# First expert's token list from counted ranks and one-hot products, the other fifteen sorted beside its products

## The chip, the cores and the metric

One NeuronCore of a Trainium2 chip runs the whole kernel. The metric is the device time of one execution in microseconds (us), as the median of several runs. TensorE is called PE, VectorE DVE, ScalarE ACT, GpSimd POOL and SyncE SP, as in the profile.

## The reference

Two layers over 512 latent tokens of width 1024. Layer 0 mixes tokens by multi-head latent attention, layer 1 by a short gated convolution; after each stands an expert-choice mixture of 16 experts, and it is there that the change acts. Every expert picks its own 64 tokens (`cap = 2 * 512 / 16`) by their gate:

```python
logits = jnp.einsum('bnd,de->ben', h, w_router, preferred_element_type=jnp.float32)
aff = jax.nn.softmax(logits, axis=1)
g, idx = lax.top_k(aff, cap)
xs = jax.vmap(lambda hb, ib: hb[ib])(h, idx)
a = jnp.einsum('becd,edf->becf', xs, w_gate)
u = jnp.einsum('becd,edf->becf', xs, w_up)
y = jnp.einsum('becf,efd->becd', jax.nn.silu(a) * u, w_down) * g[..., None].astype(h.dtype)
```

The rows of `y` are added back to the tokens that they came from. All weights are 1024 x 1024 in float32, so that one expert has three matrices of 4 MiB, and a layer's experts have 192 MiB.

## The kernel before

The program is written engine by engine; the order on each engine is that of its code, and semaphores order the engines against one another. A layer is a mixer, a router and the experts.

**Chunks.** An expert's weights are six chunks of 2048 KB (512 rows of a matrix): 0 and 1 of the gate matrix, 2 and 3 of up, 4 and 5 of down, numbered on through the experts (`n` = 6e + ...). Eleven slots hold chunks; `load_ring` (L508) on SP's queue loads chunk `RING[i]` into the slot of `RING[i - 11]` once PE has counted that one in `used`. The first ring chunks (`PIECES`) are loaded in parts as parts of their slots come free. One chunk of the first expert, `ASIDE` = 3 (the second half of up), has no slot: it lies in four pieces in tiles that are idle at that time (gate_mix, ada_part, pick with tok_ids, y_s with affT), loaded by `load_aside` (L516). PE waits for all five loads of it ahead of its first product (L1157). In layer 0, `load_ring` also reloads gate_mix with a bias of layer 1 once the chunk set aside was used (L510).

**Router.** While PE does the mixer's last product in tiles of 128 tokens, DVE makes the logits and gates of each tile (`router_part`, L1976), PE turns a tile's gates to 16 rows (`gates_T`, L1061), and DVE sorts: `best(n, r0, r1)` (L2022) does rounds of eight out of one half of the tokens, 256, for all 16 experts at once; eight rounds give the 64 best of a half. The two sorted halves are merged (L2088 to L2092), PE turns the lists to columns (L1130), and DVE writes `row_no`, `row_f` and `gate_e` for all experts (L2094 to L2097). The rounds of the first half stand between tiles; those of the second need the last tile. ACT scales each tile of 128 rows and stores it to DRAM (`store_xn`, L1506), 512 KB on ACT's own queue.

**Experts.** POOL waits for the four stores and for `slots_ready`, then gathers an expert's 64 rows (as 128 half rows) with an indirect DMA; PE turns them (`rows_T`, L1135), DVE modulates them into `xsT`, and PE runs `halves` (L1145) for gate, up and down, two chunks each:

```python
pool.wait_ge(xn_st0[L], 16 * XT // 2)
pool.wait_ge(xn_st1[L], 16 * XT // 2)
pool.wait_ge(slots_ready, L + 1)
for e in range(E):
    gather(e)
```

DVE's order in the first expert of layer 0 is: product of the two halves into `hid`, `modulate(1)` for the next expert, `take_gate_rows` (which waits for the bias that `load_ring` reloads), `pick_rows(0)`, the scaled output `y_s`. `keep_clock` (L1057) gives PE products that nobody reads while it would stand idle.

## Time and profile before

| | |
|---|---|
| median of 3 runs | 1559.65 us (1556.73, 1559.65, 1559.84) |
| span of the profiled execution | 1558.9 us, mean granted TensorE clock 0.992 |
| PE busy | 1481.5 us (95%), 6748 matmuls |
| DVE busy | 668.7 us (43%), 1147 instructions |
| ACT, POOL busy | 230.9 us (15%), 80.9 us (5%) |
| DMA | 504.96 MB, mean 324 GB/s |

The profiled execution's time is its span and what lies around it; the span is 0.75 us under the median. In the timeline a row is a group of equal instructions: its start, its length, engine, line, operation, what it writes and reads, its count, and in brackets how long the engine stood idle before it and what ended that. A landing is the time from the issue of a DMA until its last byte is counted.

### The profile page before, as it was taken

Reading aid. Unit: us, or ns where it says so; the run is one execution under the profiler, and the core shown is the slowest. Engines: PE = TensorE matmul, PEld = TensorE weight load, DVE = VectorE, ACT = ScalarE, POOL = GpSimd, SP = SyncE. Lnnn points to the kernel's source line nnn. Section 1 sums busy time; section 2 is a strip of 40 time slices with the busy share of each in tenths; the row PEclk is TensorE's granted clock in tenths of the full one; section 3 lists DMA queues with packets and bytes.
Section 4 is the critical chain, followed back from the end, with each engine's and each line's share of the span. In section 5 each row is a group of like instructions: output and inputs, shape, how many; then the busy total and the mean of one; then the engine's idle time right before and its main releaser. Section 6 shows DMA issues by size and latency. Waiting matters only on the chain.

```text
span 1558.9 us, 16161 instructions
## 1 busy us (share of the span) xinstructions
PE 1481.5 (95%) x6748; PEld 687.0 (44%) x6748; DVE 668.7 (43%) x1147; ACT 230.9 (15%) x416; POOL 80.9 (5%) x72
## 2 busy tenths in 40 slices
PE   7999999999899999999889999999899999998897
PEld 4555655554333333333222688854333333332232
DVE  2568777433723232322222778734423223232223
ACT  2134344333300000000000300014100000000000
POOL 0010010000000000000000033000000000000000
PEclk9999999999999999999999999999999999999999
DMA  9953221497699999999999913472899999999996
GB/s 322 380 179 126 87 76 54 178 381 331 237 364 425 428 425 428 426 428 427 425 429 427 387 72 111 162 276 113 307 414 427 427 426 427 426 427 427 427 427 292
DMA packets 70321, 504.96 MB, mean 324 GB/s; under 512 B 8319, under 2 KB 18782, under 8 KB 42346
## 3 DMA queue, kind: packets, MB, share of 16 engines
q1 hardware_dynamic: 66346, 490.83, 77.1%
q0 software_dynamic: 2752, 8.92, 1.6%
q10 hardware_dynamic: 1152, 4.19, 0.7%
q8 instruction: 54, 0.88, 0.2%
q14 instruction: 17, 0.14, 0.0%
HBM read 497.62 MB, written 6.29 MB: 323 GB/s over the span
## 4 chain that ended last, share of the span: by engine, by line
PE 72%; DMA 20%; DVE 6%; issue 1%; ACT 1%; SPq 1%; DVEq 0%; ACTq 0%; POOLq 0%
PE ps L1163 30%; DMA work<-in_exp_w_up_dram 12%; PE ps L1256 9%; PE ps L1010 7%; DMA ring<-in_exp_w_up_dram 6%; PE ps L1173 5%; PE ps L917 3%; PE ps L876 2%; PE ps L821 2%; PE ps L708 2%; PE ps L817 2%; PE ps L880 1%; PE ps L903 1%; PE ps L1208 1%; DMA ring<-in_ada_w_dram 1%; PE ps L1143 1%
## 5 line engine op out<-in xcount | busy, mean ns | idle before, releaser
L1163 PE MATMUL ps<-ring,small 128*64 128x512 f32 x1648 | 368.3, 595 | 16.0 <-DMA ring<-in_exp_w_gate_dram 11.2
L1163 PE MATMUL ps<-work,small 128*64 128x512 f32 x1392 | 312.0, 595 | 15.6 <-DMA work<-in_exp_w_gate_dram 12.0
L2142 DVE TENSOR_TENSOR work<-ps,work 128x1024 f32<-128x1024 f32 x120 | 141.3, 1219 | 309.4 <-PE ps L1173 309.4
L1163 PEld LDWEIGHTS ps<-ring,small 128*64 128x64 f32 x1648 | 115.0, 137 | 260.4 <-issue 227.3
L1163 PEld LDWEIGHTS ps<-work,small 128*64 128x64 f32 x1392 | 96.7, 137 | 222.6 <-issue 189.2
L1173 PE MATMUL ps<-small 64*128 64x512 f32 x480 | 127.4, 628 | 0.0
L2152 DVE TENSOR_TENSOR small<-small,ps 128x512 f32<-128x512 f32 x32 | 22.0, 687 | 175.3 <-issue 150.1
L1540 ACT ACTIVATE small<-ps 128x512 f32<-128x512 f32 x32 | 19.1, 598 | 505.8 <-PE ps L1163 505.8
L2331 POOL DMA_INDIRECT small<-xn_rows,row_no x32 | 31.1, 972 | 985.9 <-PE ps L1143 683.2
L2161 DVE SCALAR_TENSOR_TENSOR small<-ps,gate_e,gate_ffn 128x512 f32<-128x512 f32 x32 | 24.0, 750 | 129.0 <-PE ps L1163 129.0
L1544 ACT ACTIVATE small<-ps 128x512 f32<-128x512 f32 x32 | 19.1, 598 | 345.2 <-PE ps L1208 345.2
L1256 PE MATMUL ps<-ring 128*128 128x256 f32 x288 | 65.3, 380 | 0.6 <-DVE ring L2183 0.6
L1256 PE MATMUL ps<-ring,work 128*128 128x256 f32 x288 | 65.2, 379 | 0.0
L1010 PE MATMUL ps<-ring 128*128 128x512 f32 x128 | 59.4, 602 | 0.8 <-ACT ring L1428 0.8
L1010 PE MATMUL ps<-ring,work 128*128 128x512 f32 x128 | 59.4, 602 | 0.6 <-DVE work L2259 0.6
L1173 PEld LDWEIGHTS ps<-small 64*128 64x128 f32 x480 | 38.7, 185 | 47.1 <-issue 40.1
L1256 PEld LDWEIGHTS ps<-ring 128*128 128x128 f32 x288 | 54.4, 190 | 8.6 <-issue 1.2
L1256 PEld LDWEIGHTS ps<-ring,work 128*128 128x128 f32 x288 | 54.6, 190 | 7.8 <-DVE work L2232 0.5
L817 PE MATMUL ps<-work 128*128 128x512 f32 x96 | 45.3, 616 | 4.0 <-DVE work L1773 3.2
L876 PE MATMUL ps<-work 128*128 128x384 f32 x128 | 44.3, 489 | 0.6 <-issue 0.6
L1888 DVE TENSOR_REDUCE stat<-ps 128x1 f32<-128x768 f32 x32 | 30.5, 953 | 26.1 <-PE ps L880 26.1
L708 PE MATMUL ps<-ring 128*128 128x512 f32 x80 | 37.9, 607 | 0.0
(322 smaller groups left out, 1418.2 us busy)
## 6 DMA issues: line engine op xcount, KB each, us to landing
ring<-in_exp_w_down_dram SPq DMA_DIRECT2D x37, 2048.0 KB, 36.3
ring<-in_exp_w_up_dram SPq DMA_DIRECT2D x32, 2048.0 KB, 28.7
ring<-in_exp_w_gate_dram SPq DMA_DIRECT2D x31, 2048.0 KB, 36.6
work<-in_exp_w_gate_dram SPq DMA_DIRECT2D x29, 2048.0 KB, 32.3
work<-in_exp_w_up_dram SPq DMA_DIRECT2D x28, 2048.0 KB, 38.2
work<-in_exp_w_down_dram SPq DMA_DIRECT2D x27, 2048.0 KB, 31.4
ring<-in_ada_w_dram SPq DMA_DIRECT2D x34, 1024.0 KB, 8.2
ring<-in_ada_w_dram SPq DMA_DIRECT2D x4, 2048.0 KB, 8.0
```

The source lines that it names most:

```text
L708: last = mm(PS[:, c, :], w_in[:, m, c * P:(c + 1) * P], hT[:, m, CX:KEYS], start=m == 0, stop=m == KC - 1)
L817: last = mm(PS[:, b, :], kvlT[:, q, (s - XT) * P:(s - XT + 1) * P], w_kvb[:, q, n * BANK:(n + 1) * BANK], start=q == 0, stop=q == KVC - 1)
L821: last = mm(PS[:, b, 0:2 * QK], qlT[:, q, s * P:(s + 1) * P], w_qb[:, q, n * 2 * QK:(n + 1) * 2 * QK], start=q == 0, stop=q == QC - 1)
L876: mm(PS[:, 2 * j + h, 0:SCR], qT[:, j, t * P:(t + 1) * P], kT[:, j, h * SCR:(h + 1) * SCR], start=True, stop=False)
L917: last = mm(PS[:, 6, j * 2 * P:(j + 1) * 2 * P], kv[:, q, 256 * j + NOPE:256 * j + NOPE + VD], pT[j][:, q, m * 2 * P:(m + 1) * 2 * P], sta ...
L1010: last = mm(PS[:, 2 * (t % 2) + h, :], mixT[L][:, k, t * P:(t + 1) * P], w_out[L][h][:, k, :], start=k == 0, stop=k == KC - 1)
L1163: last = mm(PS[64 * h:64 * h + 64, bank, :], lhsT[:, m * P + 64 * j:m * P + 64 * j + 64], aside[m][h] if n == ASIDE else slot_rows[sl][:, ...
L1173: last = mm(PS[:, 4 + 2 * (t % 2) + h, :], pick[64 * h:64 * h + 64, t * P:(t + 1) * P], y_s[64 * h:64 * h + 64, :], start=True, stop=True)
L1256: ins = mm(PS[:, bank_of(u, q), 0:T // 2], left[:, k, :], right[:, k, :], start=k == 0, stop=k == KC // 2 - 1)
L1888: own.link(v.tensor_reduce(stat[:, 66 + j:67 + j], PS[:, 2 * j:2 * j + 2, 0:SCR], AX.XY, ALU.max))
L2142: v.tensor_tensor(row, PS[:, b:b + 2, :], row, ALU.add).then_inc(added[L], 1)
L2331: g.indirect_dma_start(out=xs, out_offset=None, in_=xn_half, in_offset=bass.IndirectOffsetOnAxis(ap=row_no[:, e:e + 1], axis=0)).then_inc( ...
```

## The change

For the first expert no list is sorted. A token's rank is the number of tokens with a larger gate (with an equal gate and a smaller number, for ties), counted on DVE by comparisons that add up their own results: PE spreads the gates of a tile over all partitions (a transpose of a broadcast column), and each tile is compared with each. Ranks compared with 0 to 63 give one-hot columns; eight small PE products of these with `aff` and a column of token numbers (column E of `aff`) give expert 0's rows and gates. `row_no[:, 0]` is ready first, and POOL's gather(0) waits for that alone beside the four stores. The sorting of the second half goes on for all experts after `modulate_first`, and PE turns the lists in the middle of expert 0's up product (`slots_turned`). gather(1), the rows' transposes and `modulate(1)` come later for it.

Since the lists occupy the tiles of the last piece of the chunk set aside until then, `ASIDE` becomes 4 (first half of down), and its last piece comes by two loads on ACT's queue, after the lists are turned. PE's wait for all five loads of that chunk is as it was.

The core of the diff:

```diff
-        ASIDE = 3
+        ASIDE = 4
...
-                load_aside(L, 2, None)
-                sp.wait_ge(slots_f, 2 * L + 1)
-                sp.wait_ge(xs_in0[L], 16)
-                load_aside(L, 3, 1)
+                load_aside(L, 2)
...
-            load_aside(0, 0, None)
-            sp.wait_ge(part_ps[0], XT)
-            load_aside(0, 3, 0)
+            load_aside(0, 0)
             sp.wait_ge(ada_sum, FIRST_LOADS + PAIRS)
-            load_aside(0, 1, None)
+            load_aside(0, 1)
...
+                def first_slots():
+                    pe.wait_ge(slots_f, 3 * L + 1)
+                    for h in range(2):
+                        for t in range(XT):
+                            last = mm(PS[64 * h:64 * h + 64, 7, 0:E + 1], one_hot[:, t, :], aff[:, t, :], start=t == 0, stop=t == XT - 1)
+                    last.then_inc(slots_T, 1)
...
                 product(3, 1, range(6, 8))
+                gates_T(2)
                 rows(3, 1)
                 logits(3, 1)
                 fold_logits(3)
-                gates_T(2)
                 gates_T(3)
+                keep_clock(2)
+                first_slots()
...
+                def slots_turned():
+                    pe.wait_ge(silu_ok, E * L + 1)
+                    for n in range(2):
+                        pe.wait_ge(slots_f, 3 * L + n + 2)
+                        for h in range(2):
+                            last = mm(PS[64 * h:64 * h + 64, (7, 0)[n], 0:E], (slots_i, slots_v)[n], ident[0:E, 0:E], start=True, stop=True)
+                        last.then_inc(slots_T, 1)
...
-                    halves(1, xsT, 6 * e + 2)
-                    if e < E - 1:
+                    halves(1, xsT, 6 * e + 2, slots_turned if e == 0 else None)
+                    if 1 <= e < E - 1:
                         rows_T(e + 1)
...
-                    if e < E - 1:
+                    if 1 <= e < E - 1:
                         pe.wait_ge(xs_mod[L], e + 5)
-                    halves(2, hidT, 6 * e + 4)
+                    halves(2, hidT, 6 * e + 4, (lambda: rows_T(1)) if e == 0 else None)
...
                     f(hid, PS[:, 0, :], ACT.Silu).then_inc(silu_ok, 1)
+                    if e == 0:
+                        act.wait_ge(slots_T, 3 * L + 3)
+                        for room, h in ((y_s, 0), (aff_room, 1)):
+                            act.dma_start(room, aside_rows(L)[:, 3, h * BANK:(h + 1) * BANK]).then_inc(aside_in, 16)
...
+                def count(t, n, row, op, to):
+                    v.tensor_scalar(to[:, 0:row.shape[1]], row, aff[:, t, 0:1], None, op, ALU.add, accum_out=above[:, t, n:n + 1])
...
+                def first_rows():
+                    own.link(v.tensor_reduce(rank, above, AX.X, ALU.add))
+                    v.tensor_tensor(one_hot, rank.unsqueeze(2).to_broadcast([P, XT, CAP]),
+                                    slot_iota.unsqueeze(1).to_broadcast([P, XT, CAP]), ALU.is_equal).then_inc(slots_f, 1)
+                    take_gates(XT - 1)
+                    dve.wait_ge(slots_T, 3 * L + 1)
+                    v.tensor_tensor(row_no[:, 0:1], PS[:, 7, E:E + 1], half_no, ALU.add).then_inc(slots_ready, 1)
...
+                first_rows()
+                best(0, 7, 8)
+                best(1, 0, 1)
...
+                modulate_first(L)
+                best(1, 1, CAP // 8)
...
                     v.tensor_tensor(hid, hid, PS[:, 1, :], ALU.mult).then_inc(hid_ok[L], 1)
+                    if e == 0 and L == 0:
+                        take_gate_rows(PAIRS)
                     if e < E - 1:
                         modulate(e + 1)
...
-                pool.wait_ge(slots_ready, L + 1)
                 for e in range(E):
+                    if e < 2:
+                        pool.wait_ge(slots_ready, 2 * L + e + 1)
                     gather(e)
```

`gates_T` now issues two transposes, one for the spread row; `keep_row`, `count` and `count_own` stand between DVE's steps of the four tiles; a few set-up steps of DVE (token numbers, 0 to 63, the mask for ties) stand at the head of `router_part(0)`, with one more 64 KB load for them. `modulate_first` moves out of `experts` unchanged. For the first expert `pick_rows(0)` now comes after `y_s`.

How rows moved, as the built programs list them. DVE in layer 0, from the last gates (`aff`) to the modulation of expert 0's rows (L2116), before; the eight rounds of MAX, MAX_INDEX and MATCH_REPLACE between the third row and the fourth are left out here:

```order
L2015 TENSOR_SCALAR aff<-probs,stat 128x16
L2019 COPY affT<-ps 16x128
L2028 MAX small<-affT 16x8
...
L2089 TENSOR_SCALAR small<-small 16x128
L2090 TENSOR_TENSOR small<-small 16x64
L2091 COPY_PREDICATED small<-small 16x128
L2092 TENSOR_TENSOR small<-small 16x128
L2094 TENSOR_SCALAR row_no<-ps,half_no 128x16
...
L2116 TENSOR_SCALAR small<-ps,scl0f,mod0f 128x64 x8
```

and now (`aff,earlier` is the count with ties, `smal` holds 0 to 63, L2006 is the modulation):

```order
L2046 TENSOR_SCALAR aff<-probs,stat 128x16
L2057 TENSOR_SCALAR small,stat<-small,aff 128x256
L2057 TENSOR_SCALAR small,stat<-ps,aff 128x128 x5
L2061 SCALAR_TENSOR_TENSOR small,stat<-ps,aff,earlier 128x128
L2065 TENSOR_REDUCE stat<-stat 128x4
L2066 TENSOR_TENSOR small<-stat,smal 128x256
...
L2070 TENSOR_TENSOR row_no<-ps,columns 128x1
...
L2006 TENSOR_SCALAR small<-ps,scl0f,mod0f 128x64 x8
```

Seven counts, a sum and a comparison stand where eight rounds and the merge stood; seven of the rounds now follow L2006.

PE in layer 0, expert 0's products (L1163) from its turned rows (L1143) to the end of its down product, before:

```order
L1143 MATMUL ps<-ident,small 128x128 x4
L1163 MATMUL ps<-work,small 64x512 x24
L1163 MATMUL ps<-gate_mix,small 64x512 x2
L1163 MATMUL ps<-ada_part,small 64x512 x2
L1163 MATMUL ps<-small 64x512 x3
L1163 MATMUL ps<-affT,small 64x512
L1143 MATMUL ps<-ident,small 128x128 x4
L1208 MATMUL ps<-ident,small 128x128 x4
L1163 MATMUL ps<-ring1,small 64x512 x8
L1163 MATMUL ps<-ring0,small 64x512 x16
```

and now (L1182 the products, L1161 the lists being turned, L1227 the turning of hid, L1151 of rows):

```order
L1151 MATMUL ps<-ident,small 128x128 x4
L1182 MATMUL ps<-work,small 64x512 x24
L1161 MATMUL ps<-ident,small 64x16 x4
L1182 MATMUL ps<-ring1,small 64x512 x8
L1227 MATMUL ps<-ident,small 128x128 x4
L1182 MATMUL ps<-gate_mix,small 64x512 x2
L1182 MATMUL ps<-ada_part,small 64x512 x2
L1182 MATMUL ps<-small 64x512 x3
L1182 MATMUL ps<-affT,small 64x512
L1151 MATMUL ps<-ident,small 128x128 x4
```

The lists are turned ahead of chunk 3; the chunk set aside is now the fifth, behind the turning of hid; and the second expert's rows are turned behind that chunk, ahead of chunk 5.

## Rows read from the trace of the kernel before

**Rows 1.** Busy time by stretch: engines, granted clock (PEclk), DMA share, GB/s

```profile
430.00:450.00 20.00, 18.64 (x89) 6.98 (x90) 4.08 (x11) 1.20 (x2) 3.36 (x4) 1.00 0.89 340
470.00:490.00 20.00, 20.00 (x94) 7.05 (x92) 5.51 (x8) 1.20 (x2) 0.96 (x1) 1.00 1.01 427
850.00:870.00 20.00, 18.52 (x84) 5.89 (x80) 6.88 (x8) 2.09 (x3) 0.00 (x0) 1.00 1.02 404
```

**Rows 2.** Chain that ended last, in order of time: start, length, what

```profile
688.11 45.42 DMA work<-in_exp_w_up_dram
```

**Rows 3.** Timeline of DVE, router of layer 0

```profile
347.07 0.16 DVE L2042 COPY cst<-ps 128x1 f32<-128x1 f32 x1 [10.76 <-PE ps L1049]
...
412.39 0.23 DVE L2015 TENSOR_SCALAR aff<-probs,stat 128x16 f32<-128x16 f32 x1
...
413.41 0.42 DVE L2028 MAX8 small<-affT 16x8 f32<-16x256 f32 x1
...
424.28 0.41 DVE L2029 FIND_INDEX8 small<-small,affT 16x8 uint32<-16x256 f32 x1
...
430.88 2.10 DVE L2116 TENSOR_SCALAR small<-ps,scl0f,mod0f 128x64 f32<-128x64 f32 x8 [4.06 <-PE ps L1143]
```

**Rows 4.** Timeline of POOL: gathers of experts 0, 1, and layer 1's expert 0

```profile
426.82 1.12 POOL L2331 DMA_INDIRECT small<-xn_rows,row_no  x1 [141.40 <-DVE row_no L2094]
431.40 0.95 POOL L2331 DMA_INDIRECT small<-xn_rows,row_no  x1 [3.46 <-PE ps L1143]
...
1109.20 0.99 POOL L2331 DMA_INDIRECT small<-xn_rows,row_no  x1 [160.70 <-issue]
```

**Rows 5.** Timeline of ACT: issue of each layer's last row store

```profile
413.23 0.33 ACTq L1511 DMA_DIRECT2D xn_rows<-small  x1
...
1095.29 0.33 ACTq L1511 DMA_DIRECT2D xn_rows<-small  x1
```

**Rows 6.** Landings: all eight row stores; layer 0's last; layer 1's last

```profile
DMA to landing us min/median/max: 2.6/2.7/10.3
...
DMA to landing us min/median/max: 8.6/8.6/8.6
...
DMA to landing us min/median/max: 9.3/9.3/9.3
```

**Rows 7.** Landing of the gather at 431.40, line L2331 alone

```profile
DMA to landing us min/median/max: 3.8/3.8/3.8
```

**Rows 8.** Timeline of PE: expert 0 of layer 0

```profile
430.38 0.75 PE L1143 MATMUL ps<-ident,small 128*128 128x128 f32 x4
431.52 10.52 PE L1163 MATMUL ps<-work,small 128*64 128x512 f32 x48 [0.40 <-DVE small L2116]
441.87 1.03 PE L1163 MATMUL ps<-gate_mix,small 128*64 128x512 f32 x4
...
445.41 0.74 PE L1143 MATMUL ps<-ident,small 128*128 128x128 f32 x4
...
447.77 10.52 PE L1163 MATMUL ps<-ring,small 128*64 128x512 f32 x48 [0.69 <-ACT small L1544]
```

**Rows 9.** Timeline of SP: chunks 16 and 17, layer 0

```profile
454.90 3.76 SPq L505 DMA_DIRECT2D ring<-in_exp_w_down_dram  x2
```

**Rows 10.** DMA issues, landing last: chunk 16 in layers 0, 1; a chunk, a piece, unhindered

```profile
ring<-in_exp_w_down_dram SPq DMA_DIRECT2D x1, 2048.0 KB, 10.9
...
work<-in_exp_w_down_dram SPq DMA_DIRECT2D x1, 2048.0 KB, 9.3
...
ring<-in_exp_w_down_dram SPq DMA_DIRECT2D x1, 2048.0 KB, 7.7
...
small<-in_exp_w_up_dram SPq DMA_DIRECT2D x1, 512.0 KB, 3.8
```

**Rows 11.** Timeline of DVE, expert 0 of layer 0: the gate rows

```profile
455.34 1.29 DVE L1645 TENSOR_TENSOR gate_mix<-ps,gate_mix 128x512 f32<-128x512 f32 x2 [7.74 <-DMA gate_mix<-in_ada_b_dram]
```

**Rows 12.** Busy time by stretch after PE's idle stretch, columns as rows 1

```profile
427.00:429.00 2.00, 2.00 (x4) 0.88 (x3) 0.00 (x0) 0.00 (x0) 0.94 (x1) 0.50 0.25 35
```

More of the change, by code:

```diff
@@ L2102, in router_part @@
+                count(3, 1, row_at(2), ALU.is_ge, xT[:, 2 * P:3 * P])
+                dve.wait_ge(affT_ps, 2 * XT * (L + 1) - 1)
+                for t in range(3):
+                    count(t, 2, row_at(3), ALU.is_gt, xT[:, (3 + t) * P:(4 + t) * P])
+                own.link(count_own(3, row_at(3), xT[:, 6 * P:8 * P]))
+                first_rows()
+                best(0, 7, 8)
+                best(1, 0, 1)
                 if L == 0:
```

174 lines of the change are left out of this document (98 added, 76 removed).

## The prediction

> **What bounds the kernel now.** First the busy time by stretch [rows 1]: PE is busy for 20 of 20 us in the middle of layer 0's experts, which looks like the bound, but the DMA share is 1.01 there and stays so to 850 to 870. The chain in order of time decides it [rows 2]: a chunk issued at 688.11, as soon as PE freed its slot, landed 45.42 us later, and PE had to have it. The DMA stream bounds the experts of either layer from their first products to their last, PE only draws from the stock of twelve chunks that was loaded ahead. So a layer ends earlier only by what the stream begins earlier, and every pause of the stream after that is lost in full.
>
> The stream begins when PE uses the first chunk, at 431.52 [rows 8]. What ends last ahead of that is read from the timelines. DVE has the last gates at 412.39, sorts from 413.41 to 424.69 (eight rounds, 11.3 us), and after merging and turning POOL gathers at 426.82 [rows 3, 4]; PE turns the rows at 430.38 and multiplies 1.14 us later [rows 8]. But another wait lies close beneath: the last row store is issued at 413.23 and lands 8.6 us later, at 421.8; in layer 1 it is 1095.29 and 9.3, so 1104.6 [rows 5, 6]. Two chunks are in flight with it; unhindered a store takes 2.6. POOL waits for that store too.
>
> **The change, part by part: A, the start.** The ranks are no longer late. The last gates are there at 412.62, two transposes (0.75 for four [rows 8]) end at 413.0, and then there are five counts of 128 columns, a sum, a comparison of 256 and eight products ahead of `row_no`. The trace has no counting instruction. DVE's nearest are 0.23 us for 16 columns [rows 3] and 0.65 for 512 [rows 11], so the eight DVE steps with `row_no` cost 1.8 to 5.2; the products are 16 matmul records of at most 0.22 (10.52 us for 48 [rows 8]), 3.5, and two half-clock `keep_clock` products stand ahead of them. Even the upper end, 421.7, stays below the store's landing, and my value, 417.5 (0.3 a step, 2.1 for the products), lies 4 us below it. So the gather starts from the store: POOL started 0.9 after its list in layer 0, and 0.27 after its release the second time (430.38 + 0.75, then 431.40 [rows 4, 8]). I take 0.5: 422.3 for 426.82, and 1105.1 for 1109.20 [rows 4]. Two pieces of the chunk set aside will be in flight with it; the gather at 431.40, with pieces in flight, landed in 3.8 [rows 7], the first one within 3.56 (430.38 - 426.82). That leaves a gain of 4.3 and 3.8, together -8.1; bounds -9.2 (POOL at 0.27, no hindrance) and -5 (0.9 and 2 us of hindrance).
>
> **M, the mixer.** Each layer's `gates_T` has four more transposes; two fall where PE waits for tile 3, two among products, 0.19 each (0.75 for four [rows 8]): +0.8 over both layers. The extra DVE steps between tiles are covered by DVE's waits for PE; the set-up steps, eight of at most 0.65, stand before L2042, where DVE waited 10.76 us [rows 3]. Without that cover they would cost up to 5. The 64 KB load lies among the first loads, I count 0 for it.
>
> **B, the stream after its start.** Times from here count from expert 0's first product (431.52 before).
> - Lists: modulation ends at 1.5 (430.88 + 2.10 [rows 3]), then seven of eight rounds, 9.9, and six small steps, 0.9: 12.3. PE is there after three chunks, at 10.35 (441.87 - 431.52 [rows 8]), so it waits 2 us; with the turning it goes on at 12.9. The sorting is thus nearly, not wholly, hidden. Behind PE's wait stands chunk 3, until 16.35.
> - From the end of up to the start of down took 2.36 (445.41 to 447.77 [rows 8]): PE wants chunk 4 at 18.7.
> - The last two loads of the chunk set aside are issued by ACT at 13.1 and 13.5, into a full stream. **This is the unknown price.** Bounds: 2.6 and 10.3, the least and the longest landing of the same 512 KB in ACT's queue [rows 6]. The loads will share the engines with ring chunks, as did the three slow stores (8.6, 9.3, 10.3), and there are two with rows half as long, so I take the longest: 23.6. PE waits 4.9 us at chunk 4.
> - Chunk 4, the second expert's rows (0.6), chunk 5: 3.45 + 0.6 + 3.45, so chunk 5 is used at 31.1 instead of 23.4 (454.90 - 431.52 [rows 8, 9]), and only then may SP load chunk 16. Before, it landed 10.9 us after issue in layer 0 and 9.3 in layer 1, with other loads ahead; unhindered it is 7.7 [rows 10]. It therefore lands at 38.9 instead of 34.3 and 32.7: the stream is 4.6 and 6.2 us late.
> - Layer 0 alone: DVE waited 7.74 us for the gate bias, with `modulate(1)` done before it [rows 11]; now `modulate(1)` stands behind that wait, and SP loads the bias only once chunk 4 is used (27.1). It lands 3.8 later, as a piece of that size did [rows 10]; the gate rows take 1.29 [rows 11] and the modulation, two of the same shape, as much. Expert 1 begins at 33.7 instead of 31.1, chunk 17 is issued at 37.2, and the stream pauses again for about 0.7.
> B is 5.3 + 6.2 = +11.5; with loads at 2.6 it would be some +4.5 (the late lists, the turned order and the bias remain), and with the clock term of the worst rival and loads of 13 us, +20.
>
> **C, the clock.** After an idle stretch of 2.5 us before 425.45 the granted clock was 0.50, so 1.2 GHz, over 427 to 429 [rows 12]. PE will stand idle for some 4 us ahead of expert 0 and again at chunk 4. At half clock a chunk takes 3.45 us more; the first of these stretches is covered by the wait for the lists. I take +1.0 for both layers; bounds 0 and +3.4.
>
> **Sum:** -8.1 + 0.8 + 11.5 + 1.0 = +5.2. The page's execution has a span of 1558.9, and the median 1559.65 stands 0.75 above it for what lies around; the sum goes to the median: **1565 us**.
>
> **One rule against the trace.** The rows say that a transfer in ACT's queue lands 6 us later when chunks are in flight [rows 6]. The Trainium skill (DMA: Bandwidth & Descriptors, Issuing engines are not separate DMA queues) says that transfers of all issuing engines run on the same 16 DMA engines and interleave; the stores agree. The same page (Queues, rings and completion order) lets an engine go round its queues a whole packet at a time. If such a turn were a whole chunk, each of the two loads would wait one out, and by that estimate the sum would be some 2 to 3 us higher; what a turn is no row here shows.
>
> **The rivals.**
> 1. *The pieces land in time* (within 5.2 us of the last issue). For it: unhindered stores take 2.6 [rows 6]. Against it: SP's queue is never empty at 13 us, for chunk 14 is just issued. B falls to 4.5: -8.1 + 0.8 + 4.5 + 1.0 = -1.8, so 1558, no change that can be told.
> 2. *The store lands early, and the ranks decide the start* (faster). The place is POOL's wait; it decides if the last store lands before about 417.5. For it: a 256 KB piece that was issued before the store is gone, and another comes later. Against it: the two chunks that the store competes with are issued as before. The gathers would start at about 418 and 1100.5, so A is -17.5: -17.5 + 0.8 + 11.5 + 1.0 = -4.2, 1555.5. The one late chunk would still be paid.
> 3. *Longer loads and a slow clock* (worse than forecast). Loads of 13 us and both layers' down products at half clock: +2.7 and +1.7 per layer, so 1573.8.
> 4. *The lists aren't beside the products.* If DVE's rounds ended far after 12.3, PE would wait for them in the up product; each us there moves chunk 4 and everything behind it one for one. At 12.3 it is in the forecast already.
>
> **How the numbers follow.** A measurement of this kernel can tell some 0.2%, 3.1 us, from no change. Forecast (with rival 4) 0.57, rival 1 0.19, rival 2 0.14, rival 3 0.10. Faster is rival 2 and the best corner of rival 1 (-9.2 + 4.5 + 0.8 = -3.9): 0.18. Same is the rest of rival 1 and the lower edge of the forecast (loads at 8.6 give two layers times 1.7 less, +1.8): 0.22. Slower: 0.60. The range runs from rival 2, 1555, to rival 3, 1574; the forecast's own is 1561 to 1570.
>
> **What would show each step.** A: gather(0) starts within 1 us of the last store's landing, about 4 us earlier against the mixer's end, with DVE's list done before. B: PE idle before its fifth chunk, released by an ACT-issued load; the DMA share drops below 1 some 26 to 31 us after expert 0's first product; DVE's `modulate(1)` of layer 0 after the gate rows. M: PE's transposes of the tiles. C: PEclk 0.50 at expert 0's start. The forecast is wrong if PE doesn't wait at chunk 4, or if the share stays at 1 through expert 0.

## The result, and the profile after

| | before | after |
|---|---|---|
| median | 1558.35 us (4 runs, 1556.73 to 1559.84) | 1576.09 us (4 runs, 1575.82 to 1578.03) |
| profiled execution | span 1558.9, clock 0.992 | span 1574.1, clock 0.985 |

The change makes the kernel slower: ratio 1.012, 95% interval 1.0108 to 1.0132. 17.7 us were lost; the forecast, 1565 us, was 5 to 7 us above the kernel before, and its range ended at 1574.

The page of the changed kernel: span, busy times, granted clock, then GB/s in 40 slices of 39 us.

```profile
span 1574.1 us, 16311 instructions
...
PE 1476.0 (94%) x6776; PEld 684.5 (43%) x6776; DVE 682.6 (43%) x1241; ACT 230.3 (15%) x416; POOL 80.8 (5%) x72
...
PEclk9999999999889999999999999999899999999999
...
GB/s 324 376 220 79 107 75 34 258 390 287 220 296 427 426 427 426 427 426 427 427 427 427 381 61 108 179 269 133 312 325 427 425 427 426 428 425 427 428 426 295
```

PE has less busy time than before although it does 28 matmuls more, so it isn't kept busier than it was. Once the experts run, the stream stays at 427 GB/s, the bound that the prediction started from; the clock's new dips (two digits of 8, 393 to 472 us, and one, 1102 to 1141) are the starts of the two layers' experts. So the loss must lie where the stream is below 427. To find it, each layer is measured from one event that both kernels have: SP's last wait for the mixer, which releases two chunk loads (402.07 and 1096.60; before 406.99 and 1089.79). The stretches are 0 to 42 us after it, from the router to within expert 0's products, and 42 to 90; the columns are PE, PEld, DVE, ACT and POOL busy, granted clock, DMA share, GB/s. Before:

```profile
406.99:448.99 42.00, 34.12 (x132) 14.94 (x134) 21.51 (x81) 7.49 (x13) 4.48 (x5) 0.92 0.83 315
448.99:496.99 48.00, 48.00 (x221) 16.15 (x218) 12.55 (x15) 1.79 (x3) 0.96 (x1) 1.00 1.01 417
1089.79:1131.79 42.00, 34.60 (x130) 13.75 (x132) 20.79 (x74) 7.49 (x13) 4.33 (x5) 0.92 0.81 304
1131.79:1179.79 48.00, 48.00 (x222) 16.27 (x219) 11.57 (x14) 1.79 (x3) 0.96 (x1) 1.00 1.01 417
```

After:

```profile
402.07:444.07 42.00, 30.73 (x134) 13.46 (x132) 24.31 (x106) 7.47 (x13) 2.08 (x2) 0.84 0.80 303
444.07:492.07 48.00, 38.47 (x160) 13.06 (x162) 11.36 (x15) 1.19 (x2) 3.13 (x4) 0.86 0.83 323
1096.60:1138.60 42.00, 28.15 (x130) 11.11 (x128) 23.53 (x99) 7.47 (x13) 1.94 (x2) 0.86 0.80 304
1138.60:1186.60 48.00, 42.33 (x188) 14.63 (x188) 10.38 (x13) 1.19 (x2) 3.40 (x4) 0.91 0.84 341
```

Call length x (1 - GB/s / 427) the **shortfall** of a stretch: the microseconds of stream that it lacks. Before it is 11.0 + 1.1 in layer 0 and 12.1 + 1.1 in layer 1, together 25.4. After it is 12.2 + 11.7 and 12.1 + 9.7, together 45.7. So the earlier start brought nothing in either layer's first stretch, and the second stretch, where the stream had hardly a pause, now lacks 10.6 and 8.6 us more. The sum is +20.3. The two profiled spans differ by 15.2, with SP's wait in layer 0 4.9 us sooner in the second, which closes to 0.2; the medians, which take in other executions, differ by 17.7.

What happens there stands in the timeline of layer 0 (PE, POOL, ACT's and SP's queues; start, length, in brackets the idle time before and its releaser):

```profile
417.77 1.12 POOL L2396 DMA_INDIRECT small<-xn_rows,row_no  x1 [137.58 <-DMA xn_rows<-small]
423.58 1.13 PE L1151 MATMUL ps<-ident,small 128*128 128x128 f32 x4 [4.02 <-DMA small<-xn_rows,row_no]
424.83 11.55 PE L1182 MATMUL ps<-work,small 128*64 128x512 f32 x48
437.14 0.41 PE L1161 MATMUL ps<-ident,small 16*64 16x16 f32 x8 [0.76 <-DVE small L2173]
437.58 0.37 ACTq L1563 DMA_DIRECT2D small<-in_exp_w_down_dram  x1
437.99 0.45 ACTq L1563 DMA_DIRECT2D affT<-in_exp_w_down_dram  x1
450.84 1.98 PE L1182 MATMUL ps<-gate_mix,small 128*64 128x512 f32 x4 [8.10 <-DMA affT<-in_exp_w_down_dram]
460.48 8.43 SPq L524 DMA_DIRECT2D ring<-in_exp_w_down_dram  x2
463.19 1.08 PE L1182 MATMUL ps<-ring,small 128*64 128x512 f32 x4 [2.76 <-DVE small L2192]
```

The same stretches in the chain of work that ended last (start, length, what), layer 0 and, in the second fence, layer 1:

```profile
408.39 8.55 DMA xn_rows<-small
...
417.77 5.77 DMA small<-xn_rows,row_no
...
437.99 12.72 DMA affT<-in_exp_w_down_dram
...
450.84 5.34 PE ps L1182 x16
...
456.20 4.30 DMA gate_mix<-in_ada_b_dram
```

```profile
1102.19 9.44 DMA xn_rows<-small
...
1112.77 4.01 DMA small<-xn_rows,row_no
...
1131.19 12.94 DMA affT<-in_exp_w_down_dram
...
1144.27 5.07 PE ps L1182 x16
```

The second of ACT's two late loads (from here "the pair") lands 12.7 and 12.9 us after its issue; PE stands 8.1 us (8.3 in layer 1) at chunk 4, does a good part of it at half clock (5.34 and 5.07 us instead of 3.45 [rows 8]), then turns rows, does chunk 5, and only at 460.48, 35.65 us after expert 0's first product, may SP load chunk 16. Before that was 23.4 us [rows 8, 9]. The stretches around chunk 4's first matmul (450.84) show the clock and the stream in layer 0:

```profile
445.00:450.00 5.00, 0.00 (x0) 0.00 (x0) 0.00 (x0) 0.00 (x0) 0.00 (x0) 0.50 1.01 413
450.00:455.00 5.00, 4.16 (x12) 1.43 (x14) 0.00 (x0) 0.00 (x0) 0.00 (x0) 0.57 0.28 118
```

Everything SP had issued was in by about 452, and the stream stood still until the bias, issued at 456.20.

Spans of single executions say less than this: SP's mixer wait in layer 0 ended anywhere from 402.1 to 407.8 us in the fourteen kernels profiled here, at 406.99 and 402.37 in two with the same code up to there. So below, medians are compared, and stretches from SP's wait on.

### The profile page after: what moved, and what is told of

The parts are those of the page before. It is cut to its first block, busy times and chain, and to the rows that moved or that the text cites. A ratio compares the mean times of both kernels' runs of the same rounds, so it can differ in the third digit from the quotient of the medians.

```text
span 1574.1 us, 16311 instructions
## 1 busy us (share of the span) xinstructions
PE 1476.0 (94%) x6776; PEld 684.5 (43%) x6776; DVE 682.6 (43%) x1241; ACT 230.3 (15%) x416; POOL 80.8 (5%) x72
## 4 chain that ended last, share of the span: by engine, by line
PE 69%; DMA 23%; DVE 6%; issue 1%; ACT 1%; SPq 1%; ACTq 0%; DVEq 0%; POOLq 0%
PE ps L1182 28%; DMA work<-in_exp_w_up_dram 12%; PE ps L1275 9%; PE ps L1015 7%; DMA ring<-in_exp_w_up_dram 6%; PE ps L1192 5%; PE ps L922 3%; PE ps L881 2%; PE ps L713 2%; PE ps L826 2%; PE ps L822 2%; DMA affT<-in_exp_w_down_dram 2%; PE ps L885 1%; PE ps L908 1%; DMA xn_rows<-small 1%; PE ps L1151 1%
## 5 line engine op out<-in xcount | busy, mean ns | idle before, releaser
L1182 PE MATMUL ps<-ring,small 128*64 128x512 f32 x1648 | 371.0, 599 | 15.9 <-DMA ring<-in_exp_w_gate_dram 9.3
L1182 PE MATMUL ps<-work,small 128*64 128x512 f32 x1392 | 313.1, 597 | 12.6 <-DMA work<-in_exp_w_gate_dram 10.1
L1182 PEld LDWEIGHTS ps<-ring,small 128*64 128x64 f32 x1648 | 115.4, 137 | 261.5 <-issue 226.1
L1182 PEld LDWEIGHTS ps<-work,small 128*64 128x64 f32 x1392 | 96.8, 137 | 219.9 <-issue 189.7
L881 PE MATMUL ps<-work 128*128 128x384 f32 x128 | 44.3, 489 | 0.6 <-issue 0.6
L1911 DVE TENSOR_REDUCE stat<-ps 128x1 f32<-128x768 f32 x32 | 30.5, 953 | 26.2 <-PE ps L885 26.2
```

Source lines behind the costliest of these rows:

```text
L881: mm(PS[:, 2 * j + h, 0:SCR], qT[:, j, t * P:(t + 1) * P], kT[:, j, h * SCR:(h + 1) * SCR], start=True, stop=False)
L1182: last = mm(PS[64 * h:64 * h + 64, bank, :], lhsT[:, m * P + 64 * j:m * P + 64 * j + 64], aside[m][h] if n == ASIDE else slot_rows[sl][:, ...
L1911: own.link(v.tensor_reduce(stat[:, 66 + j:67 + j], PS[:, 2 * j:2 * j + 2, 0:SCR], AX.XY, ALU.max))
```

## The experiments

Each was timed in three rounds beside the kernel before (median there 1557.55 to 1558.47). "Shortfall" is the sum of the four stretches, formed for each run from its own SP waits.

| run | median us | ratio to before, 95% | shortfall us | median - shortfall |
|---|---|---|---|---|
| before | 1558.35 | | 25.4 | 1533.0 |
| the change | 1576.09 | 1.0108 to 1.0132 | 45.7 | 1530.4 |
| e1_bias | 1576.82 | 1.0109 to 1.0143 | 44.3 | 1532.5 |
| e2_clock | 1575.06 | 1.0097 to 1.0131 | 42.5 | 1532.6 |
| e3_queues | 1573.06 | 1.0085 to 1.0119 | 38.8 | 1534.3 |
| e5_no_pair | 1563.37 | 1.0022 to 1.0051 | 33.4 | 1530.0 |
| e4_five_first | 1566.73 | 1.0029 to 1.0065 | 36.3 | 1530.4 |
| e6_rounds | 1573.87 | 1.0075 to 1.0109 | 41.9 | 1532.0 |
| e7_hold | 1579.92 | 1.0114 to 1.0152 | 47.6 | 1532.3 |
| e8_all | 1569.19 | 1.0041 to 1.0078 | 34.5 | 1534.7 |
| e9_spread | 1560.07 | 1.0004 to 1.0026 | 27.9 | 1532.2 |
| e11_late_alone | 1570.25 | 1.0062 to 1.0095 | 38.6 | 1531.7 |
| e10_late_chunk | 1553.37 | 0.9955 to 0.9980 | 21.7 | 1531.7 |
| e12_before_late | 1563.24 | 1.0030 to 1.0061 | 32.6 | 1530.6 |

The last column is the finding: over 26 us of medians it stays within 1530.0 and 1534.7. Within single executions it closes better still: span, less shortfall, less the moment of SP's wait in layer 0, is 1125.7 to 1127.3 us in thirteen of the fourteen, and 1123.6 in e5_no_pair, which loads 1.05 MB less, 2.5 us at 427 GB/s. So, to within 2 us, all that sets these kernels apart from SP's wait on happens in the four stretches. This is an account of where the time went; why a stretch falls short, only the runs below can say.

### One suspected cost at a time

**e1_bias**

```diff
-                    if e == 0 and L == 0:
-                        take_gate_rows(PAIRS)
                     if e < E - 1:
                         modulate(e + 1)
+                    if e == 0 and L == 0:
+                        take_gate_rows(PAIRS)
```

> Edit: in layer 0 the gate rows (with their wait for the bias) go behind modulate(1) again, as before the change; nothing else. Theory: in the changed kernel PE waited 2.76 us ahead of expert 1 for modulate(1), which stood behind DVE's wait for the bias, and chunk 17 is loaded only once the first chunk of expert 1 is used; so PE's wait there goes and the stream's second pause is shorter by as much: 2 to 2.8 us less, about 1573.5. Rival: chunk 16 is so late that this pause is hidden behind it, or PE is held by something else: 0 to 0.5 us, 1576. Layer 1 unchanged in either case.

Measured: 1576.82, no gain that can be told. PE's wait of 2.76 us ahead of expert 1 is gone (chunk 5 and the next run without a gap from 459.88 on), and layer 0's second stretch lacks 2.4 us less (9.3), as the theory has it; but its first lacks 1.0 more (13.2), and there PE took 13.10 us for the 48 matmuls of expert 0's start, not 11.55. The gate rows are a small part at most.

**e2_clock**

```diff
                             if n == ASIDE:
                                 if m == 0:
+                                    for _ in range(8):
+                                        mm(PS[:, 4, :], ident, acc[:, 0, 0:BANK], start=True, stop=True)
                                     pe.wait_ge(aside_in, 16 * 5 * (L + 1))
```

> Edit: eight products of 512 columns into a bank that nobody reads (bank 4), in both layers, ahead of PE's wait at chunk 4. Theory: PE stands idle for 8.1 and 8.3 us there, the granted clock falls to 0.50, and chunk 4 takes 5.3 and 5.1 us, not 3.45; with PE kept busy it stays at 1.00, chunk 4 takes 3.5, chunk 16 is issued 1.8 us sooner in each layer: -3.5 us, about 1572.5. Rival: the pair's landing alone sets what follows and the slow clock is made up for later: no change, 1576. In either case the landing of the pair stays at 12.7 and 12.9.

Measured: 1575.06. In layer 0 the granted clock stays at 1.00, by the stretches ahead of and in chunk 4:

```profile
444.00:451.00 7.00, 6.89 (x16) 2.96 (x16) 0.00 (x0) 0.06 (x1) 0.00 (x0) 1.00 1.01 415
451.00:455.00 4.00, 3.70 (x17) 1.06 (x16) 0.00 (x0) 0.00 (x0) 0.00 (x0) 1.00 0.36 152
```

Chunk 4 then takes 3.7 us (451.55 to 455.23), the pair lands in 12.8 and 13.8. The shortfall falls by 3.2, the median by 1.0; the ranges of the two kernels overlap (1573.86 to 1576.24 here), so a gain in time isn't shown. The half clock at chunk 4 is at most some 3 of the 17.7 us.

**e3_queues**

```diff
-                        for room, h in ((y_s, 0), (aff_room, 1)):
-                            act.dma_start(room, aside_rows(L)[:, 3, h * BANK:(h + 1) * BANK]).then_inc(aside_in, 16)
+                        act.dma_start(y_s, aside_rows(L)[:, 3, 0:BANK]).then_inc(aside_in, 16)
...
+                    if e == 1:
+                        pool.wait_ge(slots_T, 3 * L + 3)
+                        pool.dma_start(aff_room, aside_rows(L)[:, 3, BANK:2 * BANK]).then_inc(tok_ok, 16)
                     gather(e)
```

> Edit: the second of the two late aside loads is issued by POOL, on its queue, just ahead of gather(1), instead of by ACT behind the first; same rows, same time, a wait each. Theory (turns): in the 13 us in which the pair was under way ACT's queue moved 288 packets (0.52 MB) and SP's 4.92 MB, some 17 to 19 KB for each packet of the pair, which is about one packet of a ring chunk (16 KB); so each packet of the pair waits for one of SP's, and the two loads stand behind each other. On two queues their turns run side by side: each lands in about 2 + 8 x 20 KB x 16 / 427 GB/s = 8 us, PE waits some 4 us less per layer, -8 to -10 us, about 1567. Rival (bytes): the pair lands when all bytes that were issued by then have landed, 5.7 MB at 427 GB/s; then the landing stays at 12.5 to 13, and the time at 1576, or a little more for POOL's slower issue.

Measured: 1573.06, 3 us less where the theory of single turns wanted 8 to 10. The issue rows of layer 0 (KB each, us to landing):

```profile
small<-in_exp_w_down_dram ACTq DMA_DIRECT2D x1, 256.0 KB, 10.4
affT<-in_exp_w_down_dram POOLq DMA_DIRECT2D x1, 256.0 KB, 8.5
```

In the changed kernel the first lands in 10.0 and the second in 12.7. So the second behind the first costs 2.7 us, and 8 to 10 us are paid by any one load. Both theories fall in part: it is neither a wait for each row nor all bytes issued by then (both loads are in by 449.9, and the stream runs on to about 454). POOL's queue is of another kind than ACT's (`software_dynamic` in the page, ACT's is `hardware_dynamic`); this run can't tell a queue of its own from a queue of that kind.

**e5_no_pair**

```diff
                         act.wait_ge(slots_T, 3 * L + 3)
-                        for room, h in ((y_s, 0), (aff_room, 1)):
-                            act.dma_start(room, aside_rows(L)[:, 3, h * BANK:(h + 1) * BANK]).then_inc(aside_in, 16)
...
-                                    pe.wait_ge(aside_in, 16 * 5 * (L + 1))
+                                    pe.wait_ge(aside_in, 16 * 3 * (L + 1))
```

> Left out: the two late aside loads of each layer (chunk 4's last rows are then zeros or old data), and PE's wait for them; the lists, their turning and all else stay. It measures the price of the pair, term B's largest part, at one go. Theory: PE's waits of 8.1 and 8.3 us go, and with them the half clock of chunk 4 (1.8 and 1.6), and 1.0 MB in all (2.4 us of stream): chunk 16 is issued some 26 us after expert 0's first product, not 35.6, and the kernel takes 20 to 24 us less, 1552 to 1556, faster than before the change since the earlier start (1.8 and 2.9 us) then stands almost alone. Rival: the late start of the lists, the bias and the transposes bear much of the loss: at most 12 us less, 1564.

Measured: 1563.37. The pair costs 12.7 of the 17.7 us, 2.5 of them its 1.05 MB. Less than I expected, though PE's waits at chunk 4 are gone. In layer 1 the second stretch lacks only 1.6 us, as good as before; in layer 0 it lacks 7.4: PE waits 4.48 us at expert 1 (2.76 in the changed kernel), for `modulate(1)` behind the bias, issued at 449.68 and landed at 455.7. That fits the cost which e1_bias looked for and which the pair had covered; no run takes the pair and that wait away together and nothing else.

### Undoing the pause

**e4_five_first** (with the edit of e1_bias)

```diff
+                        j = 1 - i if n0 == ASIDE else i
                         n = n0 + j
...
                                 if m == 0:
-                                    pe.wait_ge(aside_in, 16 * 5 * (L + 1))
+                                    pe.wait_ge(aside_in, 16 * 3 * (L + 1))
+                                if m == 3:
+                                    pe.wait_ge(xres_in, 16 + 16 * 2 * (L + 1))
```

> Edit: in expert 0's down product chunk 5 goes ahead of chunk 4, and PE waits for the two late aside loads (on a semaphore of their own) only at chunk 4's last rows; SP loads chunk 16 as soon as chunk 5 is used, and the bias after chunk 4; the gate rows stand behind modulate(1), as in e1_bias. The lists, the start and the loads stay. Theory: the loss is the stream's pause. Summed over 2 us windows from SP's last mixer wait, the stream of the changed kernel is short of 427 GB/s by 23.9 and 21.8 us per layer, before the change by 12.1 and 13.2, and nearly all of the difference arises 48 to 72 us after that wait, when chunk 16 is issued 35.6 us after expert 0's first product and not 23.4. With chunk 5 first it is issued 22 to 24 us after it, the pause vanishes, the shortfall is 12 to 14 us again and the kernel takes about 1555 (1552 to 1558). Rival: what PE loses (8 us of waiting and 1.8 of half clock per layer) is what counts and its wait is merely moved to row 3 of chunk 4: at most 4.3 us a layer come back (what PE does in the wait now, one chunk and three quarters at most, less the order's own cost), 1567.

Measured: 1566.73, half of the hoped-for gain. Chunk 16 is issued at 449.41, some 23 us after the first product, and PE waits 0.6 and 1.4 us at chunk 4's last rows. But a wait came in its place; DVE and PE in layer 0, then in layer 1:

```profile
464.80 1.29 DVE L1671 TENSOR_TENSOR gate_mix<-ps,gate_mix 128x512 f32<-128x512 f32 x2 [13.08 <-DMA gate_mix<-in_ada_b_dram]
...
467.24 3.78 PE L1195 MATMUL ps<-small 64*128 64x512 f32 x8 [5.69 <-DVE small L2202]
```

```profile
1153.77 0.48 DVE L2202 TENSOR_SCALAR small<-small,row_f 128x512 f32<-128x512 f32 x1 [7.06 <-DMA small<-in_tok_dram]
1154.40 1.99 PE L1195 MATMUL ps<-small 64*128 64x512 f32 x8 [1.63 <-DVE small L2202]
```

The bias (issued 454.72) and the token rows (issued 1146.22) are loaded once chunk 4 is used, which is now later than chunk 5. They too go into the full stream, DVE has them 10 and 7.5 us later, and the products that add expert 0's rows wait for them.

**e6_rounds**

```diff
+                    best(1, 1, 1 + ahead)
                 modulate_first(L)
-                best(1, 1, CAP // 8)
+                best(1, 1 + ahead, CAP // 8)
...
+                    if e == 0:
+                        slots_turned()
-                    halves(1, xsT, 6 * e + 2, slots_turned if e == 0 else None)
+                    halves(1, xsT, 6 * e + 2)
```

(`ahead` is 4 in layer 0 and 5 in layer 1; ACT issues the pair ahead of its Silu.)

> Edit: four (layer 0) and five (layer 1) of the seven rounds of the second list go ahead of modulate_first, where DVE waited 6.06 and 7.60 us for the gathered rows; PE turns the lists right after expert 0's gate product, ACT issues the two late loads ahead of its Silu. Theory: the lists cost the first product nothing there; they are ready some 6.5 us after it, not 12.3, the loads are issued 8.3 us after it, not 12.8 and 13.2, and land as long after their issue as now (10 us for the first, 2.7 more for the second: the run on two queues gave 10.4 and 8.5 for one alone); so PE waits some 3.5 us at chunk 4, not 8.2, chunk 16 comes 4.5 to 5.5 us sooner in each layer: -9 to -11, about 1566. Rival: the landing is set by when the stream drains (450.7, the moment at which everything issued by then was in): the loads land no sooner, 1576; or the rounds hold up modulate_first: later than 1576.

Measured: 1573.87. The pair is issued 8.7 and 9.1 us after the first product, 4 us sooner, but lands only 2.9 us sooner in layer 0:

```profile
small<-in_exp_w_down_dram ACTq DMA_DIRECT2D x1, 256.0 KB, 8.8
affT<-in_exp_w_down_dram ACTq DMA_DIRECT2D x1, 256.0 KB, 13.9
...
454.07 1.97 PE L1181 MATMUL ps<-gate_mix,small 128*64 128x512 f32 x4 [5.89 <-DMA affT<-in_exp_w_down_dram]
```

Now the second lands 5.1 us behind the first's time, 4.9 in layer 1 (9.2 and 14.1), where it was 2.7. A 2048 KB chunk takes 2.10 MB / 427 GB/s = 4.9 us, and a half of 1024 KB takes 2.5. Between the landings of the two loads SP's queue moved a half of chunk 15 in the changed kernel (issued 439.46, landed 450.2), here all of chunk 14 (issued 443.18, landed 454.3). That fits a queue that is let in once per transfer of the other queue, not once per row; no run shows the order on an engine itself. The rival, a landing when the stream drains, falls: the second load is in at 453.9 and the stream runs on to about 458.

**e7_hold**

```diff
             load_chunk(0, RING[9])
+            sp.wait_ge(xn_ready, XT)
             load_chunk(0, RING[10])
```

(and the same in layer 1)

> Edit: chunk 11, the last one that SP loads ahead of the experts, waits for the last normalized rows (the moment of their store's issue); all else as in the changed kernel. Theory: the last row store lands in 8.6 and 9.4 us because two chunks are under way with it; with one of them gone by then it lands in 3 to 5, so that in layer 0 the ranks (413.6) and in layer 1 the store set the gather's start, and expert 0 begins 3 to 4 us sooner after SP's last mixer wait (22.8 and 21.4 now). As the stream's pauses behind it stay the same, that start is worth -4 to -7 in all: about 1570. Rival 1: the gather now shares the engines with chunk 11 and lands in 8 us or more, the start is where it was: 1576. Rival 2: the start comes sooner, but the stream stands still for those microseconds ahead of the store, so what is gained there is lost: 1574 to 1578.

Measured: 1579.92, worse than all expected. The last row store still takes 9.3 us in layer 0 and 10.3 in layer 1; chunk 11 is now issued right beside it (410.02 and 410.03 in layer 0):

```profile
xn_rows<-small ACTq DMA_DIRECT2D x1, 512.0 KB, 9.3
...
420.14 1.12 POOL L2398 DMA_INDIRECT small<-xn_rows,row_no  x1 [138.52 <-DMA xn_rows<-small]
```

So one chunk issued together with the store, with the end of chunk 10 (in at 411.9) and a piece of 512 KB beside it, delays the store as much as the two chunks that were issued 6 us ahead of it. The edit had not made the stream quiet.

**e8_all**: e4_five_first, e7_hold and one round of e6_rounds together.

> Edits of e4_five_first and e7_hold together, and one of the rounds of e6_rounds (one in either layer) ahead of modulate_first, the turning where it was. Theory: the pause after chunk 4 is gone (about 1555) and the start comes 3 to 4 us sooner per layer: 1548 to 1552, faster than before the change. Rival: the store's or the gather's sooner landing is paid for by the stream; then it is as e4_five_first, 1555; or the pair, issued sooner against the same stream, makes PE wait at chunk 4's last rows longer than chunk 5 covers: 1558 to 1562.

Measured: 1569.19, no better than e4_five_first alone (the ranges overlap, and the shortfalls stand the other way round, 34.5 and 36.3, so which part costs what isn't shown). e4's waits for the bias and the tokens are as they were: in layer 0 two of SP's chunk issues lie some 14 us apart there (464.16 and 478.5).

### The wait that took its place, and the start

**e9_spread**

```diff
-                    if e >= 1:
+                    if e >= 2:
                         spread_first(e - 1, 0)
                         spread_tile(e - 1, 1)
...
+                    if e == 1:
+                        spread_first(0, 0)
+                        spread_tile(0, 1)
...
+                    if e == 1:
+                        spread_first(0, 1)
+                        spread_tile(0, 3)
```

(the two new places are behind expert 1's up and down products; DVE's additions move likewise)

> Edit: e4_five_first, and in expert 1 alone the addition of expert 0's rows (spread products, DVE's additions) goes behind the up product instead of the gate product. Theory: in e4_five_first the pause after chunk 4 is gone, but a wait came in its place: the token rows (issued by POOL once chunk 4 is used) and in layer 0 the bias (SP) land 6 to 7 and 10 us after their issue into the full stream, PE stands 5.7 us (layer 0) and 1.6 us (layer 1) ahead of the spread products, and chunk 19 is issued 10.7 and 3.8 us late; the stream's shortfall rises from 14.7 to 20.6 in layer 0 and from 14.5 to 15.6 in layer 1. With the spread products one chunk pair later both loads are in, the shortfall ends at 14 to 15 in both layers: 6 to 7 us less, about 1560. Rival: those waits are covered by the twelve chunks in stock and the loss sits elsewhere: 1566.

Measured: 1560.07, as expected. Its second stretches:

```profile
449.50:497.50 48.00, 47.12 (x218) 16.22 (x216) 13.84 (x17) 1.79 (x3) 3.12 (x4) 1.00 1.01 414
1134.14:1182.14 48.00, 45.69 (x211) 15.64 (x209) 12.74 (x15) 1.79 (x3) 3.11 (x4) 1.00 1.01 412
```

They lack 1.5 and 1.7 us (before: 1.1 and 1.1), so term B is undone but for 1 us. What is left against before is the first stretch, 12.6 and 12.2.

**e11_late_alone** and **e10_late_chunk** (the first is the change with this edit alone, the second e9_spread with it)

```diff
             load_chunk(0, RING[9])
-            load_chunk(0, RING[10])
             sp.wait_ge(x_new[0], 2 * XT)
             load_aside(0, 0)
+            load_aside_rest(0)
+            sp.wait_ge(xs_in0[0], 16)
+            load_chunk(0, RING[10])
             sp.wait_ge(ada_sum, FIRST_LOADS + PAIRS)
             load_aside(0, 1)
-            load_aside_rest(0)
```

> Edit: the changed kernel, and of e10_late_chunk only SP's later load of chunk 11 (and the order of the aside loads with it). Theory: the earlier start that the ranks were to give is then there in full (expert 0's first product 17 to 18 us after SP's last mixer wait), everything from the first product on is as in the changed kernel, the lists, the pair and its wait included: 3 to 4 us a layer less, 1568 to 1570. Rival: the start isn't worth anything, since the stream and not PE sets the end: 1575 to 1577.

> Edit: e9_spread, and SP loads chunk 11 (the second of the two that were under way beside the last row store) only when expert 0's rows have landed; the aside loads that it can issue go ahead of it. Theory: a store or gather that is issued while a chunk is under way waits its turns and lands in 8 to 10 us (9.4 even with the one chunk of e7_hold), one issued into a quiet stream in 2.6 to 4; so the store lands some 3 us after its issue, the gather starts when the ranks are there, expert 0 begins about 17 to 18 us after SP's last mixer wait (22.8 and 21.4 in the changed kernel), and chunk 11 is loaded in the hole behind the gather that the stream has anyway while PE frees the first slots. Shortfall 9 to 11 us a layer: 1551 to 1554, faster than before the change. Rival: the hole only moves from behind the gather to ahead of it: as e9_spread.

Measured: 1570.25 and **1553.37**, both near what was expected; e10_late_chunk beats the kernel before (0.9955 to 0.9980). Its rows for the start in layer 0:

```profile
414.78 1.12 POOL L2411 DMA_INDIRECT small<-xn_rows,row_no  x1 [134.35 <-DVE row_no L2083]
418.23 0.75 PE L1153 MATMUL ps<-ident,small 128*128 128x128 f32 x4
419.38 10.52 PE L1187 MATMUL ps<-work,small 128*64 128x512 f32 x48 [0.40 <-DVE small L2019]
```

and its four stretches:

```profile
402.43:444.43 42.00, 34.14 (x166) 14.22 (x164) 25.54 (x108) 7.47 (x13) 2.07 (x2) 0.92 0.88 336
444.43:492.43 48.00, 45.19 (x208) 15.45 (x204) 13.78 (x18) 1.79 (x3) 3.74 (x5) 1.00 1.01 414
1083.27:1125.27 42.00, 32.40 (x156) 12.76 (x156) 24.52 (x101) 7.47 (x13) 1.94 (x2) 0.96 0.84 325
1125.27:1173.27 48.00, 45.59 (x210) 15.74 (x208) 12.52 (x16) 1.79 (x3) 3.12 (x5) 1.00 1.01 416
```

Here POOL is released by the ranks (DVE's `row_no`), no longer by the store, which now lands in 4.0 us; the gather lands in 3.4. The first product comes 16.95 us after SP's wait, 22.76 in the changed kernel, and the 48 matmuls take 10.52 us, not 11.55; PE no longer idles ahead of them. The first stretch lacks 9.0 and 10.0 us. In e11_late_alone the store lands in 4.1 us in both layers, and the first products come 4.4 and 3.5 us sooner than in the changed kernel; of these 7.8 us, 5.8 come back in the median.

**e12_before_late**: the same later load of chunk 11 in the kernel before.

```diff
-            load_chunk(0, RING[10])
...
                 load_aside(L, 3, 1)
+                load_chunk(L, RING[10])
```

> Edit: the kernel before the change, and only SP's load of chunk 11 moved behind the landing of expert 0's rows, as in e10_late_chunk. It asks whether e10_late_chunk needs the ranks at all. Theory: before the change the sort (list turned at 426) and not the store decides the start, so the store's sooner landing (3 us instead of 8.6) brings nothing, and the sort covers chunk 11's load where it was: loaded later, its 4.9 us of the stream fall into the time after expert 0's first product. Shortfall up by 2 to 5 us a layer, 1562 to 1568. Rival: the later load pays by itself, in this kernel too: below 1556.

Measured: 1563.24, slower than before (1.0030 to 1.0061), as expected. The start in layer 0:

```profile
422.22 1.12 POOL L2330 DMA_INDIRECT small<-xn_rows,row_no  x1 [141.54 <-DVE row_no L2093]
426.92 3.81 PE L1162 MATMUL ps<-work,small 128*64 128x512 f32 x10 [0.40 <-DVE small L2115]
```

The last store now lands in 5.6 and 5.0 us, yet the first product comes 24.55 us after SP's wait, as good as what it was (24.53): POOL waits for DVE's list, so the sort sets it. The late chunk alone costs some 6 us, the early ranks alone, with B undone (e9_spread), bring nothing, and both together (e10_late_chunk) gain 5: they are worth something only together.

## Why the prediction was wrong

The direction was right, and the signs it named all came: POOL released by the store, PE idle ahead of chunk 4 behind an ACT-issued load, the stream's pause 27 us after the first product, the granted clock at 0.50 at expert 0's start. Three sizes were wrong: what the earlier start gains (A), how long the pair takes to land (B), and the slow clock (C). Against the sum of the stretches, +20.3, the forecast's +5.2 misses 15 us: 9.2 in A, 6.7 in B and C. Point by point:

- **What bounds the kernel: right.** "Every pause of the stream after that is lost in full" is what the account by shortfall shows, to within 2 us.
- **A, the start: mis-sized, -8.1 forecast, about +1 measured.** The ranks were early (`row_no` at 413.57 in layer 0, the store in at 416.94) and the store decided, as forecast. But POOL started 0.8 and 1.1 us after the landing (0.5 forecast), and the gather landed in 5.77 and 4.01 (3.8). The first product came 1.8 and 2.9 us sooner, not 4.3 and 3.8. Then the step from the start to the stream failed: the prediction counts each microsecond of an earlier first product as one of the stream, and that isn't what came. PE idles ahead of the products and does the first of them at half clock (granted 0.50 over 424 to 426, 1.00 from 427; 11.55 us for 48, before 10.52; 7.98 for 32, before 7.09), about 1 us a layer, and SP's loads into the freed slots come as much later (chunk 14 is issued 11.6 us after the first product, before 10.6). The prediction let the wait for the lists cover that; it covers PE's time, not the slots. And the pair's 0.52 MB, 1.2 us, which the sort used to cover, now lie in the stream; A charged nothing for that (worked out, not tried by itself). Together this eats -1.8 and -2.9; the first stretch lacks 1.2 us more in layer 0 and as much as before in layer 1, some 0.8 us more in each than these two account for; that rest stays open.
- **M: +0.8 forecast.** Layer 1's mixer product, from its first matmul to SP's wait, takes 64.16 us instead of 63.94; nothing that matters.
- **B: +11.5 forecast; with C's share in it 19.2 measured** (10.6 + 8.6). The lists came at 12.30 after the first product, exactly as forecast, and PE went on at 12.65 (12.9). Then **the landing of the pair, the step called the unknown price, was mis-sized**: I took the longest landing of one store, 10.3, for a pair of loads, and 12.7 and 12.9 came. PE waited 8.1 us (4.9 forecast), and chunk 16 was issued at 35.65 (31.1); it landed in 9.4 and 8.0 us (7.7). e5_no_pair prices the pair at 12.7 us of time, and e9_spread, where the pair is in place but SP's chunks no longer wait behind it, takes B back but for 1 us. The bias made PE wait 2.76 us in layer 0; e1_bias shows that this counts for little here.
- **C: +1.0 forecast, +3.5 at chunk 4 alone** (1.9 and 1.6), and as much again at the two starts and at expert 1 of layer 0 (5.35 us for its first 16 matmuls). These are PE's microseconds; e2_clock puts the part at chunk 4 at no more than some 3 us of time.
- **The rivals.** What came is the third, longer loads and a slow clock, with 13 us as its load and 1573.8 as its time; I gave it 0.10 and ended the range on it. Its two prices were good (landings 2.4 and 2.6 us above 10.3, chunk 4 1.9 and 1.6 us longer), but that its time came within 3 us of the measured one is in part luck: A's gain of 8.1 stands in it too, and that didn't come. The second rival, the store out of the way, is what e11_late_alone makes true; it priced the sooner landing at 9.4 us beyond A, and 5.8 came.
- **Slips in the sums.** A's own terms (0.9 and 2 us) make -3.8 as its lesser bound, not -5; the 4.7 us by which the first products came sooner lie between. With loads at 2.6, B's steps leave about +1.5, not +4.5 (chunk 16 issued at 26.2, in at 33.9 against 34.3 and 32.7, and 0.7 for the bias). What lies around a span is 1.8 us (1575.91 and 1574.1 for the changed kernel), not 0.75; the profiled execution before was thus about 2 us slower than the median of 1558.35. None of these changes the forecast.

The pair shows what the prediction's rule was about. In the 13.5 us from its issue on, ACT's queue moved 0.52 MB and SP's 4.92 MB. The second load stands 2.7 us behind the first beside halves of a chunk, 4.9 to 5.1 beside a whole one (e6_rounds), and not behind it at all on another queue (e3_queues).

The Trainium skill (DMA: Bandwidth & Descriptors, Queues, rings and completion order) has an engine drain a whole packet of one queue, several descriptors, before it turns to the next. The prediction estimated from it that, if a turn were a whole chunk, each of the two loads would wait one out, 2 to 3 us a run more. The gap between the two loads, one transfer of SP's queue, agrees with that; the 8 to 10 us that the first one takes by itself are two such turns or something else, which no run here tells apart.

The same page of the Trainium skill (Issuing engines are not separate DMA queues) says that issuing on several engines saves only the time to initiate. e3_queues gained 3.0 us by it, with a landing of 8.5 instead of 12.7 for the load that was moved, so here the measurement speaks against it.

## What to carry to other kernels

Where a stream of loads is the bound, count its shortfall stretch by stretch, and ask of each change what the stream does in the time that was won. In these runs a small transfer (128 to 512 KB) that was moved from a quiet stretch into the full stream landed some 6 to 14 us after its issue, where 2.6 to 4 had been enough, and PE, standing there, lost its clock too. Give such a load its wait as late as possible, and put work ahead of the wait that frees slots for the stream. A start that is bound by a small store or gather is made earlier by holding back a big load that nobody needs yet, but only once nothing else, here the sort, sets the start.

## What was unexpected of the hardware

- In the full stream a load of 256 KB took 8.5 to 10.4 us (e3_queues), the bias of 512 KB some 10 and the token rows of 128 KB some 7 (e4_five_first): four times the bytes, half as much time again. They stood on different queues, so size and queue aren't told apart.
- The same row store of 512 KB takes 4.0 us behind one chunk issued some 6 us ahead of it (e10_late_chunk, both layers), 8.6 and 9.4 behind two such chunks (the changed kernel), and 9.3 and 10.3 with the second of them issued at the same moment as the store (e7_hold).
- Issuing a pair of loads 4 us earlier made it land 2.9 us earlier only, its landing rising from 12.7 to 13.9 us (e6_rounds).
- After eight idle microseconds PE had half its clock (granted 0.50) for the first 3 us and more of the next chunk, which took 5.34 us instead of 3.45; eight matmuls that nobody reads kept it at 1.00 (e2_clock), but gave back at most 3 us where the stream is the bound.
